# Weighted values computed in two column tiles, sigmoids ahead of the suffix' end, an earlier second gate bias, and two more ring slots

**Trace summary.** How to read it: one execution, slowest core, us unless ns; L and a number is a source line. 1 busy time by engine, 2 the same in 40 slices (tenths; PEclk the granted TensorE clock), 3 DMA queues, 4 the chain that set the end, 5 groups by cost and what they waited for, 6 DMA issues and landing times.

```text
span 587.6 us, 8463 instructions; the slowest of 8 cores (584.3 to 587.6 us)
## 1 busy us (share of the span) xinstructions
PE 560.6 (95%) x3107; PEld 446.1 (76%) x3107; DVE 308.3 (52%) x488; ACT 171.7 (29%) x233; POOL 74.9 (13%) x103
## 2 busy tenths in 40 slices
PE   2699999999999999999999999999999999989995
PEld 2588888888888888888888888999677796666631
DVE  2899676676676776733212212598177871231101
ACT  5323632322223223222112113365421164221100
POOL 2000112111121121000000000577500000000000
PEclk9999999999999999999999999999999999999999
DMA  8996576977987987642554553021998868999995
GB/s 246 333 339 231 148 228 243 297 244 260 294 233 256 304 255 256 204 142 92 181 214 162 204 208 107 37 74 60 300 327 281 278 224 268 338 340 341 339 349 193
DMA packets 24520, 138.52 MB, mean 236 GB/s; under 512 B 2848, under 2 KB 3104, under 8 KB 12192
## 3 DMA queue, kind: packets, MB, share of 16 engines
q1 hardware_dynamic: 16416, 108.62, 55.3%
q0 software_dynamic: 8064, 29.36, 16.1%
HBM read 137.71 MB, written 0.26 MB: 235 GB/s over the span
## 4 chain that ended last, share of the span: by engine, by line
PE 81%; DMA 7%; DVE 6%; issue 2%; SPq 2%; ACT 1%; DVEq 0%; ACTq 0%
PE ps L1081 19%; PE ps L1079 19%; PE ps L1080 19%; PE ps L1270 9%; DMA ring<-stream 6%; PE ps L1133 2%; PE ps L1137 2%; PE ps L1141 2%; DMA h<-xT 2%; SPq L351 2%; PE ps L1221 2%; PE ps L1222 1%; PE ps L1223 1%; DVE best L937 1%; DVE score L939 1%
## 5 line engine op out<-in xcount | busy, mean ns | idle before, releaser
L767 DVE TENSOR_TENSOR w_lo<-raw,w_hi 128x2048 fp32r<-128x2048 f32 x29 | 66.5, 2292 | 116.7 <-ACT w_hi L514 116.7
L1079 PE MATMUL ps<-n_hi,w_hi 128*128 128x512 f32 x312 | 121.6, 390 | 0.0
L1080 PE MATMUL ps<-n_lo,w_hi 128*128 128x512 f32 x312 | 121.4, 389 | 0.0
L1081 PE MATMUL ps<-n_hi,w_lo 128*128 128x512 f32 x296 | 115.1, 389 | 0.0
L514 ACT ACTIVATE w_hi<-raw 128x2048 fp32r<-128x2048 f32 x29 | 55.4, 1911 | 80.1 <-PE ps L1081 79.9
L1079 PE MATMUL ps<-mid,w_hi 128*128 128x512 f32 (+1 forms) x208 | 74.3, 357 | 0.0
L1081 PE MATMUL ps<-mid,w_lo 128*128 128x512 f32 (+1 forms) x208 | 74.1, 356 | 0.0
L1080 PE MATMUL ps<-mid,w_hi 128*128 128x512 f32 (+1 forms) x208 | 74.1, 356 | 0.0
L1079 PEld LDWEIGHTS ps<-n_hi,w_hi 128*128 128x128 f32 x312 | 58.6, 188 | 12.5 <-issue 0.4
L724 DVE SCALAR_TENSOR_TENSOR ada_ring<-ada_ring,sc 128x1024 f32<-128x1024 f32 x56 | 66.4, 1220 | 3.0 <-DMA ada_ring<-ada_rest 2.9
L1080 PEld LDWEIGHTS ps<-n_lo,w_hi 128*128 128x128 f32 x312 | 58.6, 188 | 12.2
(11 more groups left out here) (245 smaller groups left out, 719.8 us busy)
## 6 DMA issues: line engine op xcount, KB each, us to landing
ring<-stream SPq DMA_DIRECT2D x59, 1024.0 KB, 13.2
ada_ring<-ada_rest POOLq DMA_DIRECT2D x56, 512.0 KB, 7.7
raw<-up SPq DMA_DIRECT2D x18, 1024.0 KB, 7.9
raw<-down SPq DMA_DIRECT2D x11, 1024.0 KB, 5.9
slab<-ada_head SPq DMA_DIRECT2D x8, 1024.0 KB, 24.7
first_raw<-first_up SPq DMA_DIRECT2D x8, 512.0 KB, 23.2
h<-xT SPq DMA_DIRECT2D x4, 512.0 KB, 8.9
ring<-xw SPq DMA_DIRECT2D x1, 800.0 KB, 5.2
```

The source lines that it names most:

```text
L767: v.tensor_tensor(w_lo[u % 2][:], raw[u % 2][:], w_hi[u % 2][:].bitcast(F32), ALU.subtract).then_inc(lo_done, 1)
L1079: pe.matmul(dst, whi, xhi, start=first, stop=False, skip_group_check=True)
L1080: pe.matmul(dst, whi, xlo, start=False, stop=False, skip_group_check=True)
L1081: return pe.matmul(dst, wlo, xhi, start=False, stop=last, skip_group_check=True)
```

**Timings so far.**

- median of 3 runs: 597.44 us (591.42 to 597.79)
- the profiled execution: 589.17 us
- span of its slowest core (the other cores): 587.6 us (584.3 to 587.4)
- TensorE busy, weight load busy: 560.6 us (95%), 446.1 us (76%)
- VectorE, ScalarE busy: 308.3 us (52%), 171.7 us (29%)
- ScalarE's wait for the suffix' end, before the first `a_sb`: 5.0 us
- a table load on ScalarE: 1.28 us
- HBM read: 137.71 MB, 235 GB/s over the span
- DMA rate from 392 to 406 us, the end of the first FFN: 31 GB/s
- last landing of a weight, end of the last matmul: 581.4 us, 583.6 us

**Computes.**

```python
n = modulate(rmsnorm(h, g_mix[l]), sh2, sc2)
proj = n @ w_in[l]
...
# mixer A, stick-breaking: strict marks keys before the query
z = jnp.einsum('bqhd,bshd->bhqs', q_blk, k) * scale
log1m = jnp.where(strict, jax.nn.log_sigmoid(-z), 0.0)
after = lax.cumsum(log1m, axis=3, reverse=True) - log1m        # the suffix sum
a = jnp.where(strict, jnp.exp(jax.nn.log_sigmoid(z) + after), 0.0)
y_sb = jnp.einsum('bhqs,bshd->bqhd', a, v)
# mixer B: top 128 keys by an indexer's score, softmax, one shared key/value head
p = jax.nn.softmax(logits, axis=-1)
y_d = jnp.einsum('bhqk,bqkd->bhqd', p, v_sel)
...
gates = jax.nn.sigmoid(n @ w_gate[l] + b_gate[l])
g_sb, g_d = jnp.split(gates, 2, axis=-1)
mixed = (g_sb * (y_sb @ w_proj_sb[l]) + g_d * (y_d @ w_proj_dsa[l])) @ w_out[l]
h = h + gt2[:, None, :] * mixed
n3 = modulate(rmsnorm(h, g_ffn2[l]), sh3, sc3)
h = h + 0.5 * gt3[:, None, :] * swiglu(n3, w1_ffn2[l], w3_ffn2[l], w2_ffn2[l])
```

**Change tried.** It has four parts.

1. **Weighted values.** `yd` was four matmuls of 64 rows by 512 columns; it becomes eight of 64 by 256, the two heads of a pair in two column tiles. `ysb` was sixteen matmuls of 128 by 128, of which half of each result was used, after all four `a_sb` were ready; it becomes thirty-two of 64 by 64 in two column tiles, ordered by key block, each block waiting for its own `a_sb`. ScalarE's copies of the results change in number: four instead of two for `yd`, one instead of two for `ysb`. VectorE's copies of the transposed weights go to the place of the logits instead of a tile of their own.
2. **Sigmoids.** ScalarE computes the gates' sigmoids before it waits for the suffix sum, not after the exponentials, and loads its tables for them there.
3. **Second gate bias.** VectorE adds it after the first row minimum instead of after the third.
4. **Ring.** Temporaries move out of slots 16 and 17, which are free when the first FFN ends; twelve loads can be issued then instead of ten. After `V_V1` six slots come free instead of eight.

```diff
@@ -63,9 +63,9 @@
 USED = [*range(V_K), *range(V_G, V_G + 4), V_K, *range(V_G + 4, V_PS), V_K + 1, V_V1, V_PD, V_PS, V_PD + 1, V_PS + 1,
         *range(V_O, V_END)]
 JOINED = {V_K + 1: [(11, "used"), (14, "z")],
-          V_V1: [(12, "used"), (13, "used"), (18, "used"), (10, "p"), (16, "suffix"), (17, "yd"), (15, "ysb")]}
+          V_V1: [(12, "used"), (13, "used"), (18, "used"), (10, "yd"), (15, "ysb")]}
 SLOTS = 19
-FREE = [(k, "down") for k in range(RING + 1)]
+FREE = [(k, "down") for k in (*range(RING + 1), 16, 17)]
 SLOT_OF, FREED_BY = {}, {}
 freed = 0
 for v in range(V_END):
@@ -177,11 +177,10 @@
         ring_at += [raw_at, raw_at + 4 * SLOT, mid_at + RING * 4 * SLOT, mid_at + (RING + 1) * 4 * SLOT, n_hi_at]
         ring = [sb(f"ring{i}", [P, SLOT], at=at) for i, at in enumerate(ring_at)]
         ring_lo = [sb(f"ring_lo{i}", [P, SLOT], F32R, at=at) for i, at in enumerate(ring_at)]
-        kd_hi, kd_lo, ki_hi, ki_lo = (sb(name, [P, S], F32R, at=mid_at + RING * 4 * SLOT + i * 2048)
-                                      for i, name in enumerate(("kd_hi", "kd_lo", "ki_hi", "ki_lo")))
-        pT = sb("pT", [P, NB, S], at=mid_at + (RING + 1) * 4 * SLOT)
+        kd_hi, kd_lo = (sb(name, [P, S], F32R, at=h_at + 10240 + i * 2048) for i, name in enumerate(("kd_hi", "kd_lo")))
+        ki_hi, ki_lo = (sb(name, [P, S], F32R, at=raw_at + i * 2048) for i, name in enumerate(("ki_hi", "ki_lo")))
         ksbT = sb("ksbT", [P, NT, S], at=raw_at)
-        vsb = sb("vsb", [P, NB, S], at=raw_at + 4 * SLOT)
+        vsb = sb("vsb", [P, 2, NB, 256], at=raw_at + 4 * SLOT)
         x_hi = [sb(f"x_hi{s}", [P, KD * XW // 2], F32R, at=at) for s, at in enumerate((ada_at + 4096, sc_at))]
         n_own = sb("n_own", [P, KD, OWN], at=ada_at)
         h_own = sb("h_own", [P, KD, OWN], at=ada_at + 2048)
@@ -206,17 +205,17 @@
         sq_sum = sb("sq_sum", [P, 2, OWN], at=h_at + 6400)
         score = sb("score", [P, S], at=h_at + 8192)
         own_t = sb("own_t", [P, KD, OWN], at=h_at + 8192)
-        pT_at = mid_at + (RING + 1) * 4 * SLOT
-        penalty = sb("penalty", [P, S], at=pT_at)
-        not_valid = sb("not_valid", [P, S], at=pT_at + 2048)
-        far = sb("far", [P, S], at=pT_at + 4096)
-        future = sb("future", [P, S], at=pT_at + 6144)
+        v1_at = raw_at + 4 * SLOT + 4096
+        penalty = sb("penalty", [P, S], at=v1_at)
+        not_valid = sb("not_valid", [P, S], at=v1_at + 2048)
+        far = sb("far", [P, S], at=v1_at + 2048)
+        future = sb("future", [P, S], at=raw_at + 4096)
         vd = sb("vd", [P, NB, HD], at=h_at + 14336)
         ksq = sb("ksq", [P, NB, HD], at=h_at + 15360)
         sp = sb("sp", [P, NB, S], at=h_at)
         sp_lo = sb("sp_lo", [P, NB, S], F32R, at=h_at)
         a_sb = sb("a_sb", [P, NB, S], at=h_at)
-        sp_hi = [sb(f"sp_hi{c}", [P, 2, S], F32R, at=h_at + 10240 if c else mid_at + RING * 4 * SLOT + 4096) for c in range(2)]
+        sp_hi = [sb(f"sp_hi{c}", [P, 2, S], F32R, at=h_at + 10240 if c else nt_at) for c in range(2)]
         mid_own = sb("mid_own", [P, KF, OWN], at=n_hi_at + 8192)
         y_tok = sb("y_tok", [P, S], at=n_hi_at + 13824)
         gates = [sb(f"gates{y}", [P, S], at=at) for y, at in enumerate((ada_at + 4096, sc_at + 2048))]
@@ -332,13 +331,13 @@
 
         @block.sync
         def _(sp_q):
-            joins = {"z": (z_done, 2), "p": (p_t, NT), "suffix": (suf_done, 1), "yd": (yd_mm, 1), "ysb": (ysb_mm, 1)}
+            joins = {"z": (z_done, 2), "yd": (yd_mm, 1), "ysb": (ysb_mm, 1)}
 
             def load(v):
                 slot = SLOT_OF[v]
                 if v < RING:
                     sp_q.wait_ge(down_units, v + 1)
-                elif v == RING:
+                elif FREED_BY[v] == "down":
                     sp_q.wait_ge(down_tiles, 2 * KD)
                 else:
                     event, u = FREED_BY[v]
@@ -588,7 +587,7 @@
 
                 act.wait_ge(*((v_tile, c + 1) if th == 0 else spent((V_V0, V_V1)[c])))
                 bank = ((5, 6), (4, 7))[c][th]
-                a.activation(vsb[:, 2 * th:2 * th + 2, c * 256:(c + 1) * 256],
+                a.activation(vsb[:, c, 2 * th:2 * th + 2, :],
                              ps[:, bank, :].rearrange("p (b n) -> p b n", n=256), ACT.Copy).then_inc(v_done, 1)
 
             act.wait_ge(own_h_done, 1)
@@ -673,23 +672,23 @@
             values(0, 1)
             values(1, 1)
 
+            a.preload_act_table(ACT.Sigmoid)
+            for y in range(2):
+                act.wait_ge(gate_done, y + 1)
+                a.activation(gates[y][:], gates[y][:], ACT.Sigmoid).then_inc(sig_done, 1)
+            a.preload_act_table_set("natural_log_exp_and_others")
             act.wait_ge(suf_done, 1)
             act.wait_ge(consts, 15)
             for b in range(NB):
                 a.activation(a_sb[:, b, :], ps[:, Z_BANKS[b], :], ACT.Exp, bias=key_bias[:, b:b + 1]).then_inc(a_done, 1)
-            a.preload_act_table(ACT.Sigmoid)
-            for y in range(2):
-                act.wait_ge(gate_done, y + 1)
-                a.activation(gates[y][:], gates[y][:], ACT.Sigmoid).then_inc(sig_done, 1)
             act.wait_ge(yd_mm, 1)
             for n, (own, _) in enumerate(HALVES):
-                a.activation(yd_own[own, :, :], ps[0:HD, 4, :].rearrange("p (t n q) -> p t n q", n=2, q=OWN)[:, :, n, :],
-                             ACT.Copy).then_inc(yd_done, 1)
+                for y, (at, _) in enumerate(HALVES):
+                    a.activation(yd_own[own, 2 * y:2 * y + 2, :],
+                                 ps[at, 4, 0:HALF].rearrange("p (t n q) -> p t n q", n=2, q=OWN)[:, :, n, :],
+                                 ACT.Copy).then_inc(yd_done, 1)
             act.wait_ge(ysb_mm, 1)
-            for n, (own, _) in enumerate(HALVES):
-                a.activation(ysb_own[own, :, :],
-                             ps[own, 2, :].rearrange("p (t n q) -> p t n q", n=2, q=OWN)[:, :, n, :],
-                             ACT.Copy).then_inc(ysb_done, 1)
+            a.activation(ysb_own[:], ps[:, 1, 0:NT * OWN].rearrange("p (t q) -> p t q", q=OWN), ACT.Copy).then_inc(ysb_done, 1)
             for c in range(2):
                 act.wait_ge(mg_turned, c + 1)
                 a.activation(mg_own[:, 4 * c:4 * c + 4, :],
@@ -998,9 +997,10 @@
 
             for t in range(NT - 1):
                 add_far(t)
-            for t in range(NT - 1):
+            least(0)
+            add_bias(1)
+            for t in range(1, NT - 1):
                 least(t)
-            add_bias(1)
             add_far(NT - 1)
             least(NT - 1)
             softplus(0)
@@ -1014,14 +1014,13 @@
             softplus_lo(1)
             for t in range(NT):
                 dve.wait_ge(p_t, t + 1)
-                v.tensor_copy(pT[:, :, t * P:(t + 1) * P],
-                              ps[:, (3, 0)[t % 2], :].rearrange("p (b n) -> p b n", n=P)).then_inc(pT_done, 1)
+                v.tensor_copy(logit[:, t, :], ps[:, (3, 0)[t % 2], :]).then_inc(pT_done, 1)
 
             dve.wait_ge(sig_done, 2)
             for c in range(2):
                 d = slice(c * 256, (c + 1) * 256)
                 dve.wait_ge(*spent(V_PD + c))
-                v.tensor_tensor(gated_d[:, d], gates[1][:, d], ps[:, (1, 7)[c], 0:256], ALU.mult).then_inc(gated, 1)
+                v.tensor_tensor(gated_d[:, d], gates[1][:, d], ps[:, (2, 7)[c], 0:256], ALU.mult).then_inc(gated, 1)
                 dve.wait_ge(*spent(V_PS + c))
                 v.tensor_tensor(mixed[:, d], gates[0][:, d], ps[:, 5 + c, 0:256], ALU.mult).then_inc(gated, 1)
                 dve.wait_ge(gated, 2 * c + 2)
@@ -1410,18 +1409,22 @@
             pe.wait_ge(pT_done, NT)
             pe.wait_ge(vd_done, 2)
             for b in range(NB):
-                ins = pe.matmul(ps[0:HD, 4, :], vd[:, b, :], pT[:, b, :], start=b == 0, stop=b == NB - 1,
-                                skip_group_check=True)
+                for n, (own, _) in enumerate(HALVES):
+                    ins = pe.matmul(ps[own, 4, 0:HALF], vd[:, b, :], logit[:, 2 * n:2 * n + 2, b * P:(b + 1) * P],
+                                    start=b == 0, stop=b == NB - 1, skip_group_check=True)
             ins.then_inc(yd_mm, 1)
-            pe.wait_ge(a_done, NB)
-            for t in range(NT):
-                for b in range(NB):
-                    ins = pe.matmul(ps[:, 2, t * P:(t + 1) * P], vsb[:, b, t * P:(t + 1) * P], a_sb[:, b, t * P:(t + 1) * P],
-                                    start=b == 0, stop=b == NB - 1, skip_group_check=True)
+            for b in range(NB):
+                pe.wait_ge(a_done, b + 1)
+                for t in range(NT):
+                    for n, (own, _) in enumerate(HALVES):
+                        q = slice((2 * t + n) * OWN, (2 * t + n + 1) * OWN)
+                        d = slice((t % 2 * 2 + n) * OWN, (t % 2 * 2 + n + 1) * OWN)
+                        ins = pe.matmul(ps[own, 1, t * OWN:(t + 1) * OWN], vsb[:, t // 2, b, d], a_sb[:, b, q],
```

(7 more changed lines are left out.)

**Forecast.** TensorE was taken as the bound, with the DMA stream just behind it. Terms of 1.1 + 1.7 + 0 + 2.3 = 5.1 us saved (0.9%) led to a forecast of 592.0 us, range 588.5 to 596.5.

**Outcome.** The kernel now needs 1.1% less time.

| | before | changed |
|---|---|---|
| median of 22 runs each, us | 591.22 | 592.04 |
| lowest | 590.15 | 583.32 |
| ratio of the two, 95% interval | | 0.9885 (0.9844 to 0.9925) |
| the profiled execution, us | 589.17 | 583.81 |
| spans of its cores | 584.3 to 587.6 | 578.8 to 582.3 |

The change makes the kernel 1.15% faster (0.75% to 1.56%), some 6.8 us of 591. The plain medians don't show it, because in 13 of the changed kernel's 22 executions two or four cores of one die were held back (granted clock 0.961 to 0.977, ends some 8 us after the others'), while its other nine took 583.3 to 584.4 us against 590.2 to 591.7 us in 14 of the 22 of before, and the ratio leaves most of those held back out.

A forecast was written before the change was run, and what follows sets the result against it.

The forecast's parts named there:

- The level: Whole kernel: 592.0 us, range 588.5 to 596.5, worked out from 597.44, the median of the first three runs.
- `ysb` in two column tiles: Product `ysb`: 64 instructions take 3.2 to 4.4 us against 3.8, nothing saved, but it needn't wait for the last exponential.
- The forecast's bad case: Product `ysb`: matmuls step at 0.12 us, 7.7 us instead of 3.8, a hole of 4 us more, end near 600 us.
- The waits for the last weights: Last down products: TensorE's 2.3 us of waiting go, as the last landing moves some 7 us, more than TensorE gains.
- The second gate bias: Ahead of the values: added two row minima sooner, it is ready as TensorE gets there, about 1.1 us saved.
- `yd` in two column tiles: Product `yd`, 3.6 us: the work halves to 16 instructions of 0.12 us, 1.9 us in all, 1.7 saved.
- The ring's worth: Weight stream: 2 MB less behind the hole around 480 us, 6 us at 333 GB/s; only 2.3 us of waits counted.
- The sigmoids "on no path": ScalarE: the sigmoids fit into its wait for the suffix and were on no path; no term in the sum.

**Why the prediction was right in direction and wrong in two terms and in level.**

The main cause of the gain is a shorter TensorE chain, with the stream of weights kept just ahead of it. In the two profiles of the result, as means of eight cores, the two products of weighted values took 3.94 us instead of 7.35, the wait for the second gate bias went and the values behind it started 1.18 us sooner, and the second FFN took 1.14 us less, 0.61 of it in waits for weights. That makes 5.8 us of the mean span. The timed runs gave a ratio of 0.9885 (0.9844 to 0.9925), some 6.8 us of 591. The half microsecond of the second FFN that isn't waits is in products that the change leaves alone; its up products took 42.14 to 45.04 us by core in the changed kernel, with the granted clock.

The forecast was a sum, 1.1 (gate bias) + 1.7 (`yd`) + 0 (`ysb`) + 2.3 (waits for weights) = 5.1 us. The same terms measured 1.2 + 1.8 + 1.6 + 0.6 = 5.2. The sum met the gain by luck, as two wrong terms cancel: `ysb` was 1.6 us too low and the waits 1.7 too high. What put the forecast of 592.0 us outside its range was neither but the level it was taken from.

- **The level: the step that put the time out of the range.** 592.0 us with a range from 588.5 was worked out from 597.44, the median of the first three runs, which were 591.42, 597.44 and 597.79. (597.44 less 5.1 is 592.3, not 592.0.) Over 22 runs the median of before was 591.22 and its lowest 590.15; the ratio of 0.9885 puts the changed kernel near 584, and its nine shortest executions were 583.3 to 584.4 us, below the range. As a ratio the forecast, 0.991, lies inside the measured interval. That the changed kernel's plain median, 592.04 us, meets the forecast is luck: it lies among the 13 executions in which some cores ran some 8 us longer. The profiled execution, 589.17 us, stood beside the 597.44 and gave the better base.
- **`ysb` in two column tiles: a term set to nothing that was 1.6 us.** The forecast was 3.2 to 4.4 us, so nothing saved, because weight loads were thought to keep the step of an instruction near the 0.07 us of the nearest paired group, which has 128 columns. The 64 instructions of 64 columns took 2.03 us, 0.03 us each. Paired instructions take 0.12 us at 256 columns, 0.07 at 128 and 0.03 at 64: the step halves with the columns all the way down. The 64 weight loads lasted 138 ns each in the mean, 8.8 us in all, and kept their path busy for 2.0 us, so several were under way at a time. As they fill those 2.0 us, the trace doesn't tell whether loads or columns set the step of 0.03 us; it shows that loads don't hold it at 0.07. The product and its hand-over now take 2.15 us instead of 3.77. With both products in their old forms the stretch from `yd` to the first projection was 7.35 us again on all eight cores, without a wait for the stream behind it. The forecast's bad case, 7.7 us for `ysb` and a time near 600 us, needed a step of 0.12 us and so didn't come.
  The Trainium skill, page TensorEngine Tiling (Array Packing), section Instruction Overhead, gives an overhead of about 60 cycles for a matmul and says that one with a free dimension of 1 takes as long as one with 60. By that rule 64 columns are just above the floor. The trace fits it, with a step that still halved from 128 to 64 columns; no run here has fewer columns, so none shows the floor. The same page of the Trainium skill, under Key Properties, says that different tiles can run weight loads and matmuls in parallel; the trace agrees, with steps of 0.03 us under loads of 138 ns.
- **The waits for the last weights: right in kind, too large in size.** All 2.3 us of them were to go, as on the slowest core, because the stream would gain more than TensorE. But cores differ: the waits were 0 to 2.6 us before, 1.34 in the mean, and 0 to 2.5 after, 0.73 in the mean. The last down product that waited for its weight began at 581.0 us before (mean of six cores) and at 574.9 after (five cores), 6.0 us sooner where 7 had been forecast. TensorE reached the second FFN 4.7 us sooner instead of the 2.8 in the forecast's own terms, so on some cores the two still meet.
- **The second gate bias: right.** The forecast was 1.1 us; TensorE's 1.3 us of idle time ahead of the last values went on all eight cores, and they start 1.18 us sooner. No run took this part alone.
- **`yd` in two column tiles: right.** The forecast was 1.7 us saved. The step from its start to the next product went from 3.58 to 1.78 us.
- **The ring's worth: right in kind.** It was put down as worth only the waits, not the 6 us of its 2 MB. With the ring alone the kernel took 0.9988 (0.9969 to 1.0007) of the time before. On a third chip, as means of four cores, the ring alone brought 0.3 us, all parts without it 1.9 and all together 5.0; without it TensorE waited 2.5 to 3.5 us for weights, with it not at all. So the 2 MB matter because of the other parts: the shorter chain would otherwise have run into the stream.
- **The sigmoids "on no path": true of the kernel before only.** There the copies of `yd` ended 1.6 us before the projection that needs them started. With both products short, they are what the projection waits for. With the sigmoids back behind the exponentials TensorE waited 2.60 us for these copies on every core, on five of eight the clock then fell as well, and the kernel was at 0.9994 (0.9976 to 1.0012) of before. The forecast's number wasn't hurt, as the change does move the sigmoids; but the move counted for nothing in it, and without it most of the gain goes.
  The Trainium skill, page ScalarE: Activation LUTs, section What ACT_TABLE_LOAD costs, has 1,283 ns for the load and 1,380 ns of drain. The trace agrees on the load, 1.28 us; of a drain it shows nothing between load and sigmoids (the load begins at 482.92 us, the first sigmoid at 484.21). The wait of 2.60 us is the part of load (1.28 us), sigmoids (1.15 us) and copies (1.14 us) that reached beyond the end of `ysb`.

Open: what the ring alone gains where the kernel before does wait for weights, 1.34 us in the mean on the chip of the result. It was run on two other chips. On one the kernel before has no trace; on the other it waited only 0.2 us in the mean of four cores, and the ring alone gained 0.3.

**What to carry to other kernels.**

Where two resources finish close together, price a change by what each of them does after it: here, on the one chip where both kernels and both parts were run, neither the shorter chain (1.9 us) nor the deeper ring (0.3 us) was worth much alone, and both together were worth 5.0 us. After shortening a step, look again at everything that had slack against it; ScalarE's copies behind a table load, which had 1.6 us to spare, became a 2.6 us wait where the load was left in place. And take the base of an absolute forecast from the lowest repeatable level, the profiled execution's own time among it, not from a median of three that differ by 1%.

**What the runs showed of the hardware.**

- Two column tiles of 64 keep halving the step down to 64 fp32 columns: 0.12, 0.07 and 0.03 us an instruction at 256, 128 and 64 columns, with 64 weight columns to each.
- Short idle stretches of TensorE are followed by lower granted clock on some cores and not on others of the same execution. In the changed kernel core 0 was 1.27 and 0.98 us idle around the norm of the second FFN, and then ran at the lower level, 1.2 GHz, for over 4 us: the first 64 instructions of the second FFN took 10.0 us. Cores 1, 2, 3, 4 and 6 had idled just as long and took 7.13 us. That is why core 0 was the slowest, without a single wait for the stream. Its windows (granted clock third from the end):

```profile
510.00:512.00 2.00, 0.73 (x10) 0.68 (x11) 1.01 (x2) 0.63 (x2) 0.00 (x0) 1.00 1.00 352
512.00:514.00 2.00, 1.02 (x16) 0.79 (x14) 1.49 (x5) 1.97 (x4) 0.00 (x0) 0.69 1.02 328
514.00:516.00 2.00, 2.00 (x12) 1.20 (x10) 1.14 (x5) 0.50 (x2) 0.00 (x0) 0.50 0.87 291
516.00:518.00 2.00, 2.00 (x13) 1.18 (x11) 0.00 (x0) 0.00 (x0) 0.00 (x0) 0.50 0.97 344
518.00:520.00 2.00, 2.00 (x14) 1.32 (x12) 0.00 (x0) 0.00 (x0) 0.00 (x0) 0.60 1.04 344
```

- The kernel before took 591, 626 and 645 us (medians) on three chips. Cores' mean granted clocks in the profiles were 0.98 to 1.00 on the first, 0.89 to 0.92 on the second (edited kernels) and 0.86 to 0.94 on the third: the difference is far more than the change is worth.
